# Turning T out of the corrected U, instead of correcting it, in the block inverse of the gated linear heads

## The edit

In the first five levels the product and the subtraction that corrected `T` are left out. After VectorE has subtracted from `U`, TensorE transposes the corrected `U` into the PSUM banks that the left-out product used, and ScalarE copies it into `T`. ScalarE's loop over six levels becomes five levels with the copies of `M` and of `T`, and a last one with those of `M` alone.

```diff
@@ TensorE, level(k, last)
                     for a in range(2):
                         pe.wait_ge(s["m_sb"], it * 12 + k * 2 + a - 1)
                         pe.wait_ge(s["u_up"], it * 14 + k * 2 + a - 1)
-                        if not last:
-                            for i in range(2):
-                                mm = pe.matmul(ps[:, 2 + a, 128 * i:128 * i + 128], m["U"][:, 2 * a + i, :],
-                                               m["M"][:, 2 * a + i, :], start=True, stop=True)
-                            mm.then_inc(s["tm_mm"], 1)
                         for i in range(2):
                             mm = pe.matmul(ps[:, 5 + a, 128 * i:128 * i + 128], m["M"][:, 2 * a + i, :],
                                            m["U"][:, 2 * a + i, :], start=True, stop=True)
                         mm.then_inc(s["mu_mm"], 1)
+                    for a in range(0 if last else 2):
+                        pe.wait_ge(s["u_up"], it * 14 + k * 2 + a + 1)
+                        for i in range(2):
+                            mm = turn(ps[:, 2 + a, 128 * i:128 * i + 128], m["U"][:, 2 * a + i, :])
+                        mm.then_inc(s["tm_mm"], 1)
@@ ScalarE, chunk(l, c, more)
-                with act.Fori(1, 7) as k:
+                def products(k):
                     for a in range(2):
                         act.wait_ge(s["m_mm"], it * 12 + k * 2 + a - 1)
                         copy(m["M"][:, 2 * a:2 * a + 2, :], two(4 if a else 7)).then_inc(s["m_sb"], 1)
+
+                with act.Fori(1, 6) as k:
+                    products(k)
+                    for a in range(2):
+                        act.wait_ge(s["tm_mm"], it * 10 + k * 2 + a - 1)
+                        copy(m["T"][:, 2 * a:2 * a + 2, :], two(2 + a)).then_inc(s["t_up"], 1)
+                products(6)
@@ VectorE, level(k, last)
                     for a in range(2):
                         hs = slice(2 * a, 2 * a + 2)
-                        if not last:
-                            dve.wait_ge(s["tm_mm"], it * 10 + k * 2 + a - 1)
-                            dve.tensor_tensor(m["T"][:, hs], m["T"][:, hs], two(2 + a), ALU.subtract).then_inc(s["t_up"], 1)
                         dve.wait_ge(s["mu_mm"], it * 12 + k * 2 + a - 1)
                         dve.tensor_tensor(m["U"][:, hs], m["U"][:, hs], two(5 + a), ALU.subtract).then_inc(s["u_up"], 1)
```

## What the kernel has to compute

```python
kb = kc * bc[..., None]
lmat = jnp.where(strict, jnp.einsum('nbhid,nbhjd->nbhij', kb, kc) * decay, 0.0)
amat = lmat + jnp.eye(c, dtype=jnp.float32)
u = lax.linalg.triangular_solve(amat, vc * bc[..., None], left_side=True, lower=True, unit_diagonal=True)
w = lax.linalg.triangular_solve(amat, kb * jnp.exp(gc)[..., None], left_side=True, lower=True,
                                unit_diagonal=True)
...
def step(s, inp):
    q_i, k_i, u_i, w_i, g_i, qk_i = inp
    v_new = u_i - jnp.einsum('bhcd,bhde->bhce', w_i, s)
    o = (jnp.einsum('bhcd,bhde->bhce', q_i * jnp.exp(g_i)[..., None], s)
         + jnp.einsum('bhij,bhje->bhie', qk_i, v_new))
    ...
```

## Where the time went without the edit

| | value |
|---|---|
| time, median of three runs | 3217.22 us (3216.16 to 3219.14) |
| span of the profiled execution | 3216.6 us |
| mean granted TensorE clock | 0.953 |
| TensorE matmuls busy | 2966.3 us, 92% |
| VectorE busy | 1520.2 us, 47% |
| ScalarE busy | 659.4 us, 21% |
| chain that ended last: TensorE, VectorE, ScalarE | 86%, 5%, 2% |
| lines 908, 916, 920 in that chain | 1%, 2%, 2% |

### Its profile

How to read it: one execution, slowest core, us unless ns; L and a number is a source line. 1 busy time by engine, 2 the same in 40 slices (tenths; PEclk the granted TensorE clock), 3 DMA queues, 4 the chain that set the end, 5 groups by cost and what they waited for, 6 DMA issues and landing times.

```text
span 3216.6 us, 45977 instructions
## 1 busy us (share of the span) xinstructions
PE 2966.3 (92%) x16542; PEld 2415.0 (75%) x16542; DVE 1520.2 (47%) x2818; ACT 659.4 (21%) x1257; POOL 172.0 (5%) x207
## 2 busy tenths in 40 slices
PE   6999999998888889999979999999888979899996
PEld 4888878887765568888768888788786657688885
DVE  5444545436554544445354453453465544544534
ACT  1111001223364211110011100122334541111000
POOL 3000000000032000000000000000002320000000
PEclk8999999989998899999989999999899989999998
DMA  8422222210178633222232222222104684223121
GB/s 162 124 78 79 59 85 61 70 56 27 33 229 225 187 87 83 78 79 59 69 98 79 78 62 73 75 67 77 57 0 138 210 237 140 66 78 86 55 81 55
DMA packets 366164, 301.12 MB, mean 94 GB/s; under 512 B 14738, under 2 KB 338540, under 8 KB 365842
## 3 DMA queue, kind: packets, MB, share of 16 engines
q1 hardware_dynamic: 341756, 217.98, 24.3%
q0 software_dynamic: 24256, 81.11, 8.6%
HBM read 287.21 MB, written 14.45 MB: 94 GB/s over the span
## 4 chain that ended last, share of the span: by engine, by line
PE 86%; DVE 5%; ACT 2%; DMA 2%; issue 2%; DVEq 1%; SPq 0%; ACTq 0%; POOL 0%; POOLq 0%
PE banks L689 30%; PE banks L745 17%; PE banks L801 13%; PE banks L712 5%; PE banks L1237 4%; PE banks L656 3%; PE banks L916 2%; PE banks L920 2%; PE banks L908 1%; DMA arena<-in_cache_v,layer_cache_rows 1%; PE banks L1068 1%; DVE normed_or_mixed L1666 1%; ACT arena L1303 1%; PE banks L1132 1%; PE banks L821 1%
## 5 line engine op out<-in xcount | busy, mean ns | idle before, releaser
L801 PE MATMUL banks<-normed_or_mixed,weight_slots 128*128 128x272 f32 x1792 | 416.4, 394 | 10.5 <-DVE normed_or_mixed L1666 10.5
L801 PEld LDWEIGHTS banks<-normed_or_mixed,weight_slots 128*128 128x128 f32 x1792 | 342.3, 191 | 83.1 <-DVE normed_or_mixed L1666 12.1
L689 PE MATMUL banks<-arena 128*128 128x272 f32 x1408 | 345.2, 399 | 14.6 <-DVE arena L1691 14.6
L689 PE MATMUL banks<-normed_or_mixed,arena 128*128 128x272 f32 x1408 | 337.0, 392 | 0.0
L689 PEld LDWEIGHTS banks<-arena 128*128 128x128 f32 x1408 | 272.4, 194 | 75.0 <-DVE arena L1691 17.7
L689 PEld LDWEIGHTS banks<-normed_or_mixed,arena 128*128 128x128 f32 x1408 | 267.5, 190 | 55.1
L1303 ACT ACTIVATE hidden_or_projected<-banks 128x1024 f32<-128x1024 f32 (+4 forms) x160 | 137.3, 864 | 224.3 <-PE banks L656 145.1
L745 PE MATMUL banks<-hidden_or_projected,keys_values_by_token 128*128 128x272 f32 x704 | 177.0, 392 | 0.0
L745 PE MATMUL banks<-arena,keys_values_by_token 128*128 128x272 f32 x704 | 169.2, 392 | 0.0
L745 PE MATMUL banks<-hidden_or_projected,weight_slots 128*128 128x272 f32 x704 | 169.2, 392 | 0.0
L656 PE MATMUL banks<-constants,hidden_or_projected 128*128 128x128 f32 (+2 forms) x880 | 133.6, 304 | 26.2 <-DMA hidden_or_projected<-in_x_sample 12.4
(11 more groups left out here) (373 smaller groups left out, 4313.9 us busy)
## 6 DMA issues: line engine op xcount, KB each, us to landing
weight_slots<-in_w_down SPq DMA_DIRECT2D x128, 256.0 KB
weight_slots<-in_w_in SPq DMA_DIRECT2D x28, 1024.0 KB
keys_values_by_token<-in_w_gate SPq DMA_DIRECT2D x48, 512.0 KB, 5.1
keys_values_by_token<-in_w_up SPq DMA_DIRECT2D x48, 512.0 KB, 5.2
weight_slots<-in_w_gate SPq DMA_DIRECT2D x40, 512.0 KB, 5.0
weight_slots<-in_w_up SPq DMA_DIRECT2D x40, 512.0 KB, 5.1
hidden_or_projected<-in_cache_win_k SPq DMA_DIRECT2D x112, 128.0 KB, 5.2
weight_slots<-in_w_down SPq DMA_DIRECT2D x64, 192.0 KB
```

What stands on the lines that cost most here:

```text
L689: mm = pe.matmul(ps[:, bank, 0:HALF], weights[:, k, :], acts[:, k, :], start=first and k == 0, stop=k == 3, skip_group_check=True)
L801: mm = pe.matmul(half(bank + 2 * u, h), wslot[:, slot, at:at + 128], hT[:, k, h * HALF:(h + 1) * HALF], start=k == 0, stop=k == KD - 1)
```

## Expected

TensorE's pace was to give way to a chain of latencies in each level. Per chunk 4 x 0.45 - 0.7 + 0.4 = 1.5 us, times 8 is 12 us (3229), plus 4 us for the clock: 3233 us, range 3221 to 3252.

## Timing with the edit

The kernel now needs 0.70% more time.

The changed kernel takes 3240.24 us, the median of four runs (3235.93 to 3243.92), against 3216.69 us (3211.15 to 3219.14) for the kernel before: slower, ratio 1.0070 with a 95% interval of 1.0053 to 1.0087.

What follows compares the result with a forecast made beforehand.

Steps and rivals of the forecast that it cites:

- the chain's length: Steady levels: the chain from one level's first product to the next takes 3.50 us, 0.45 us more than before.
- The other side that was weighed: Steady levels: drain and mask overlap more, levels about 3.1 us, kernel about 3210 us; faster was given 0.08.
- The mask and its drain: Steady level: VectorE masks LK from 1.22 to 1.91 us and drains; first subtraction not before 2.13, its product done by 1.8.
- The first levels: First level of each chunk: TensorE at 1.2 GHz, products bound it, the shorter list saves about 0.7 us.
- The slow start of the second level: Second level of each chunk: still starts at the slow clock and loses about 0.4 us.
- a later rise of the clock in some chunks: Some chunks: the clock rises later, 4 us added to the kernel's forecast time.
- idle gaps would keep the clock low in the steady levels: Idle gaps might keep the clock at 1.2 GHz, losing some 60 us; thought unlikely.
- The chain's term: Levels two to five of each chunk: 4 x 0.45 us lost per chunk, in eight chunks.

## Looking back

### Why the prediction was right

**The outcome.** Slower by about 16 us (3233 us, 3221 to 3252) was forecast, and the kernel took 3240.24 against 3216.69 us, a ratio of 1.0070 (1.0053 to 1.0087). The main cause is that `T` now follows from the corrected `U`. In the kernel before both were corrected side by side, and TensorE's own work set the pace: 24 passes, 2.7 us, with one wait of about 0.3 us for the copy of `M`, in a steady level of 3.05 us. In the changed kernel a level is one chain through three engines: product, copy of `M`, product, subtraction, transposes, copy of `T`. That chain takes 3.55 us, while TensorE has 2.2 us of passes in it. Levels two to five of eight chunks make 32 x 0.50 = 16 us of the 19.7 us by which the traces show the chunks to have grown.

**The step that carried it: the chain's length.** It was put at 3.50 us and measured 3.55. Its links hold too: counted from the level's first product, the first subtraction was put at 2.13 us and started at 2.16, and the copy of `T` was put at 2.98 and started at 3.11. That it is the chain, and not anybody's work, shows from two runs. With 0.44 us of dead products a level put back on TensorE, a level took 3.56 us. With every instruction kept but the products no longer waiting for the copied `T`, it took 3.2 to 3.4 us, and the kernel 3229.78 us. The other side that was weighed, levels of 3.1 us and a kernel of about 3210 us, did not come.

The Trainium skill's page "TensorE: Matmul & The Clock Gate" (Part 4: PE-mode transpose) says that a transpose's output lands in PSUM, so a copy has to follow. The traces agree: the copy, here on ScalarE, is the link that a transpose brings with it, and from the start of the transposes to the next product it is 0.91 us (0.47 to the copy, 0.44 behind it), though a transpose starts every 0.11 us.

**The mask and its drain.** The first subtraction was said to wait for the mask of `LK`, some 0.3 us beyond the product. The wait is there, but it is 0.15 us: with the mask written early into another tile, and its drain with it, a level fell from 3.55 to 3.40 us. The start that was forecast for the subtraction was right; its excess over the product was too large because the product itself came later than was counted (the second products start 1.27 us into the level and not 1.16, and their first result reaches VectorE 0.74 us on). The same edit on the kernel before left its steady level at 3.05 us: the change put the mask on the path.

**The first levels.** A saving of 0.7 us each was forecast, on the ground that fewer products run there at 1.2 GHz; the mean was 0.20. The step that failed is that products alone bind this level, so that a shorter list shortens it by as much: the wait for the second subtraction was put at nothing there. Chain of waits of the changed kernel, first level of the third chunk (start us, us, what), and below it the row of the second pair's weight loads in the timeline:

```profile
808.03 2.08 PE banks L915 x8
810.13 0.43 DVE arena L2004
...
810.61 0.69 PE banks L656 x2
811.29 0.86 PE banks L908 x3
```

```profile
810.61 0.29 PEld L656 LDWEIGHTS banks<-constants,arena 128*128 128x128 f32 x2 [0.49 <-DVE arena L2004]
```

At the slow clock (granted 0.50) all eight passes that correct `U` (2.08 us), the second subtraction (0.43) and the second transposes (0.69) come before the next product. The program has the second pair's transposes ahead of the next level's products, and TensorE's weight loads stood 0.49 us for that subtraction. The copy of `T` is not what holds there: with the products no longer waiting for it the first level still took 6.03 us, against 6.10.

**The slow start of the second level.** 0.4 us a chunk were forecast, and 4 us in all for a later rise of the clock in some chunks, together 7.2 us; the mean was 0.56 us, 4.5 us in all: none in the first chunk of a layer, 0.9 in the last two. That idle gaps would keep the clock low in the steady levels was thought unlikely, and it stayed at 1.00 there. The clock is not the main cause: with dead products that hold it at 2.4 GHz in both orders, the kernels took 3231.17 and 3212.46 us, still 18.7 us apart. In those two traces the second level had next to no slow start, and the first level was 0.28 us longer in the new order instead of 0.20 shorter (means of eight chunks): what the slow clock took in the second level it had given back in the first.

**A term left out.** The sixth level, which was not changed, grew by 0.10 us: its first eight passes take 1.16 us instead of 1.06. In the rows of both kernels they take 1.06 where other work of TensorE runs up to them and 1.16 behind a wait, which is what the changed kernel has there.

**How near the sum came is partly luck.** The 16 us that were forecast are 14.4 for the chain, -5.6 for the first levels and 7.2 for the clock. In the traces these were 16.0, -1.6 and 4.5, and the sixth level added 0.8. The saving in the first levels and the cost of the clock were both put too high, and the two errors partly cancel. The chain's term, which decides the direction, needed no such help.

**What stays open.** The traces explain 19 to 20 us. The medians are 23.5 apart, and two of the four executions of the changed kernel, near 3244 us, have no trace here. Their mean granted clocks are on record, 0.950 and 0.951 against 0.953 in the other two, so they probably lost more to the slow clock; where in the program is not shown.

### What to carry to other kernels

Where an engine is filled by independent products that stand side by side, taking some away gains nothing if what replaces them must wait for the others' result: sum the chain of latencies of the new order, start to start, through every engine and copy, and compare it with the work of the engine that sets the pace now. Work that lay hidden under the old pace (here a mask on VectorE) can come onto the path. Where the program puts the second half's small instructions ahead of the first half's next large one, a wait of the small ones holds the large one up too.

### What the runs showed of the hardware that was not expected

- A turn of TensorE's loop probably costs about 0.2 us where nothing else hides it. With the products no longer waiting for the copied `T`, a level took 3.38 to 3.43 us where the loop turns and 3.21 where it leaves for the unrolled sixth level, with 0.21 us of "issue" ahead of the weight load at a turn.
- The granted clock stayed at 1.00 in the changed kernel's steady levels, with TensorE's passes filling 2.2 of 3.55 us. In a chunk's first level it fell and came back later than before. In the third chunk TensorE had waited 1.93 us, ran eight passes in 1.16 us and waited 1.82 us again, with a granted clock of 0.97 over those passes and 0.50 from there to the level's end; eight passes still took 2.05 us as the second level began (granted 0.54), where the kernel before was at full clock again (1.00).
- Twelve dead products a chunk made the kernel before a little faster, ratio 0.9985 (0.9976 to 0.9995), because the useful products behind them ran at 2.4 GHz: the first level of the third chunk took 4.47 us at a granted clock of 1.00 instead of 6.26. In the trace the levels of the eight chunks are 11.6 us shorter in sum, while the median fell by only 4; what the rest of the span lost stays open.
